# Two-block transformer on one core: branch ahead of the last two experts' down products, two adjoining norms computed together by pieces

## What was changed

The branch now stands behind the gate and up products of expert 31; the down products of experts 30 and 31 and the last `combine` come behind it (`finish`). SyncE issues the first two HGRN tiles behind its branch. `combine` also writes `gained`, H times the gain of the final norm, piece by piece of 512 columns. ScalarE sums the squares of H and of `gained` by pieces. With s the sum of squares of H and g that of `gained`, the factor of both norms together is 1/sqrt(g/D + eps·(s/D + eps)), and it is applied to `gained`. H itself, needed only for later additions, is written behind that from `gained`. One unit is split on ScalarE ahead of the squares instead of four units ahead of the last copy, the next behind the normalised pieces. GpSimd's clears begin behind the last piece of the norm. The general path waits for less and has its buffers elsewhere.

```diff
@@ sp_before, sp_after issues them now
             for n in range(15, NW):
                 sp_weights(n)
-            sp_tile()
-            sp_tile()
@@ act_split
                 elif u >= N1 + 4:
-                    act.wait_ge(*LAST.dve.got("H", 1))
+                    act.wait_ge(*MOE.pe.got("dn", NE - 1, 1))
@@ pe_experts
                 gate_up(e, mid)
-                if e >= 1:
+                if 1 <= e < NE - 1:
                     down(e - 1)
-            turn_hid(NE - 1)
-            down(NE - 1)
-            combine(NE // 4 - 1)
+
+            def finish():
+                down(NE - 2)
+                turn_hid(NE - 1)
+                down(NE - 1)
+                combine(NE // 4 - 1)
+            return finish
@@ act_experts (the loop as in pe_experts)
-            act_warm(ACT.Sqrt)
-            act_split(N1 + 4)
-            down(NE - 1)
+            def finish():
+                act_warm(ACT.Sqrt)
+                down(NE - 2)
+                down(NE - 1)
+            return finish
@@ dve_experts (the loop as in pe_experts)
-            def combine(p_):
+            def combine(p_, last=None):
...
                         dve.tensor_tensor(hs, hs, b_[c_bank(p_, n)][:, :], ALU.add).then_inc(*M.dve.inc("H", p_, n))
+                        if last:
+                            dve.wait_ge(*LD["wrow"].got())
+                            dve.wait_ge(*M.dve.got("H", p_, n))
+                            dve.tensor_tensor(gained[:, t_, 512 * j:512 * j + 512], hs, wrow[:, 512 * j:512 * j + 512],
+                                              ALU.mult).then_inc(*last.dve.inc("G", t_, j))
...
-            turn_hid(NE - 1)
-            dve_split(N1 + 4)
-            down(NE - 1)
-            combine(NE // 4 - 1)
+            def finish():
+                down(NE - 2)
+                turn_hid(NE - 1)
+                down(NE - 1)
+                combine(NE // 4 - 1, LAST)
+            return finish
@@ act_close and dve_close are gone
+        def act_last_norm():
+            S = LAST
+            act_split(N1 + 1)
+
+            def squares(x, src, t, j, col):
+                act.activation(xs3[:, t, 512 * j:512 * j + 512], src[:, t, 512 * j:512 * j + 512], ACT.Square,
+                               accum_out=st[:, col:col + 1]).then_inc(*S.act.inc(x, t, j))
+
+            for t in range(2):
+                for j in range(2):
+                    act.wait_ge(*MOE.dve.got("H", NE // 4 - 1, 2 * t + j))
+                    squares("h", H, t, j, 16 + 2 * t + j)
+                    act.wait_ge(*S.dve.got("G", t, j))
+                    act.wait_ge(*S.act.got("h", t, j))
+                    squares("g", gained, t, j, 8 + 2 * t + j)
+            for t in range(2):
+                act.wait_ge(*S.dve.got("sum", t))
+                act.activation(st[:, 32 + t:33 + t], st[:, 28 + t:29 + t], ACT.Sqrt, bias=st[:, 26 + t:27 + t],
+                               scale=1.0 / D).then_inc(*S.act.inc("root", t))
+
+        def dve_last_norm():
+            S = LAST
+            for t in range(2):
+                dve.wait_ge(*S.act.got("h", t, 1))
+                dve.tensor_tensor(st[:, 24 + t:25 + t], st[:, 16 + 2 * t:17 + 2 * t], st[:, 17 + 2 * t:18 + 2 * t], ALU.add).then_inc(*S.dve.inc("sumH", t))
+                dve.wait_ge(*S.dve.got("sumH", t))
+                dve.tensor_scalar(st[:, 26 + t:27 + t], st[:, 24 + t:25 + t], EPS / D, EPS * EPS, ALU.mult, ALU.add).then_inc(*S.dve.inc("eps", t))
+                dve.wait_ge(*S.act.got("g", t, 1))
+                dve.tensor_tensor(st[:, 28 + t:29 + t], st[:, 8 + 2 * t:9 + 2 * t], st[:, 9 + 2 * t:10 + 2 * t], ALU.add).then_inc(*S.dve.inc("sum", t))
+                dve.wait_ge(*S.act.got("root", t))
+                dve.reciprocal(st[:, t:t + 1], st[:, 32 + t:33 + t]).then_inc(*S.dve.inc("r", t))
+
+        def act_first_out():
+            S = LAST
+            act.wait_ge(*S.dve.got("sumH", 1))
+            act.wait_ge(*EPSV.got("eps"))
+            act.activation(st[:, 36:38], st[:, 24:26], ACT.Sqrt, bias=epst[:, 0:1], scale=1.0 / D).then_inc(*S.act.inc("rootH"))
+            act.wait_ge(*S.dve.got("rH"))
+            for t in range(2):
+                act.wait_ge(*NORM.dve.got(3, "x", 3))
+                act.activation(H[:, t, :], gained[:, t, :], ACT.Copy, scale=st[:, 4 + t:5 + t]).then_inc(*S.act.inc("H", t))
+
+        def dve_first_out():
+            S = LAST
+            dve.wait_ge(*S.act.got("rootH"))
+            dve.reciprocal(st[:, 4:6], st[:, 36:38]).then_inc(*S.dve.inc("rH"))
@@ pool_after
-            pool.wait_ge(*LAST.dve.got("H", 1))
+            pool.wait_ge(*NORM.dve.got(3, "l", 7))
@@ act_hgrn
-            act_norm(3, xs3, "norm_mix_2", 0, [(LAST.dve, ("H", 1))])
+            act_last_norm()
+            act.wait_ge(*LAST.dve.got("r", 1))
+            act_norm_out(3, xs3, gained, "norm_mix_2", 0, lambda: act_split(N1 + 2))
+            act_first_out()
@@ dve_hgrn
-            dve_norm(3, xs3, "norm_mix_2", 0, [(LAST.dve, ("H", 1))])
+            dve_last_norm()
+            dve.wait_ge(*LAST.dve.got("r", 0))
+            dve_norm_out(3, xs3, gained, "norm_mix_2", 0, lambda: dve_split(N1 + 1))
+            dve_first_out()
@@ after
             pool_after()
             sp_after()
+            finish["pe"]()
             pe_hgrn()
...
-            act_close()
+            finish["act"]()
             act_hgrn()
...
-            dve_close()
+            finish["dve"]()
             dve_hgrn()
```

More of the change, by code:

```diff
@@ L397, in layout @@
     wg, wu, wd = (io[n].rearrange("l e k c -> (l e) k c") for n in ("expert_w_gate", "expert_w_up", "expert_w_down"))
-    wbuf = [at(us_at + 16384 * i, [P, 4096], F32, "wf") for i in range(3)]
+    wbuf = [at(o, [P, 4096], F32, "wf") for o in (us_at + 8192, us_at + 32768, split_at)]
     w_items = []
@@ L412, in layout @@
     at_item = {item: n for n, item in enumerate(w_items)}
+    assert {w_slot[n] for n in range(NW - 4, NW)} == {0, 12, 13, 14}
     slot_end = {s: max(n for n in range(NW) if w_slot[n] == s) for s in range(NS)}
@@ L444, in layout @@
     xs3 = at(m.place, [P, 2, D], F32, "xs3")
+    gained = at(region, [P, 2, D], F32, "gained")
     v_, g_, S_, o_ = m.new([P, 2, D]), m.new([P, 8, T]), m.new([P, 8, 3, P]), m.new([P, 8, T])
@@ L487, in layout @@
     FF, ML = [Trio(new, f"ffn{l}") for l in range(2)], Trio(new, "mla")
-    LAST = Trio(new, "first_block")
+    LAST = Trio(new, "last_norm")
     def build(pe, dve, act, sp, pool):
@@ L624, in act_norm, with act_norm_out @@
             act.wait_ge(*S.dve.got(i, "rstd"))
-            if wname is None:
-                return
+            act_norm_out(i, xs, H, wname, w0, between)
+        def act_norm_out(i, xs, src, wname, w0, between=None):
+            S = NORM
             for c in range(4):
-                act.activation(xs[:, 1, 256 * c:256 * c + 256], H[:, 1, 256 * c:256 * c + 256], ACT.Copy,
+                act.activation(xs[:, 1, 256 * c:256 * c + 256], src[:, 1, 256 * c:256 * c + 256], ACT.Copy,
                                scale=st[:, 1:2]).then_inc(*S.act.inc(i, "x", c))
@@ L647, in dve_norm, with dve_norm_out @@
             dve.wait_ge(*S.dve.got(i, "rstd"))
-            if wname is None:
-                return
+            dve_norm_out(i, xs, H, wname, w0, between)
+        def dve_norm_out(i, xs, src, wname, w0, between=None):
+            S = NORM
             for c in range(4):
-                dve.tensor_scalar(xs[:, 0, 256 * c:256 * c + 256], H[:, 0, 256 * c:256 * c + 256], st[:, 0:1], None,
+                dve.tensor_scalar(xs[:, 0, 256 * c:256 * c + 256], src[:, 0, 256 * c:256 * c + 256], st[:, 0:1], None,
                                   ALU.mult).then_inc(*S.dve.inc(i, "x", c))
@@ L1718, in sp_fallback @@
             F = FALL
-            sp.wait_ge(*MOE.dve.got("H", NE // 4 - 1, 3))
-            sp.wait_ge(*MOE.act.got("out", NE - 1, 1))
+            sp.wait_ge(*MOE.dve.got("hid", NE - 1))
             for e in range(NE):
@@ L1726, in sp_fallback @@
                     sp.dma_start(wbuf[j][:, :].rearrange("p (q x) -> p q x", q=4), rows).then_inc(*FW[j].inc(e, by=16))
+            sp.wait_ge(*F.dve.got("H", NE - 1, 3))
         fu = xg[1][:, :, :].rearrange("p (t a) n -> p t (a n)", t=2)
@@ L1733, in pe_fallback @@
             F = FALL
-            pe.wait_ge(*MOE.dve.got("H", NE // 4 - 1, 3))
-            pe.wait_ge(*MOE.act.got("out", NE - 1, 1))
+            pe.wait_ge(*MOE.dve.got("hid", NE - 1))
+            pe.wait_ge(*MOE.act.got("sg", NE - 1))
             pe.wait_ge(*F.dve.got("u"))
@@ L1763, in pe_fallback @@
                     done.then_inc(*F.pe.inc("dn", e, n))
+            pe.wait_ge(*F.dve.got("H", NE - 1, 3))
         def act_fallback():
             F = FALL
-            act.wait_ge(*MOE.dve.got("H", NE // 4 - 1, 3))
+            act.wait_ge(*MOE.dve.got("hid", NE - 1))
             for k in range(8):
@@ L1778, in act_fallback @@
```

(10 more changed lines are left out.)

## The program it belongs to

```python
def first_block(x, ...):                       # DEPTH = 1
    h = x + _hybrid_mixer(_rmsnorm(x, norm_mix_w), ...)
    h = h + _hierarchical_moe(_rmsnorm(h, norm_ffn_w), ...)   # 32 experts, top 2 of one group of 8
    return _rmsnorm(h, norm_final_w)

def second_block(x, ...):
    for layer in range(2):
        h = _rmsnorm_2(x, norm_mix[layer])
        x = x + (_hgrn2_mixer(h, ...) if layer == 0 else _mla_mixer(h, ...))
        x = x + _conv_ffn(_rmsnorm_2(x, norm_ffn[layer]), ...)
    return x

def _rmsnorm(x, w):
    return x * lax.rsqrt(jnp.mean(x * x, axis=-1, keepdims=True) + 1e-6) * w
```

## Baseline

| | before |
|---|---|
| median of 3 runs | 1644.17 us (1643.47 to 1646.41) |
| the profiled execution's own time | 1645.8 us |
| its span | 1644.3 us |
| PE busy | 1415.9 us (86%) |
| DVE busy | 840.1 us (51%) |
| ACT busy | 664.2 us (40%) |
| POOL busy | 10.8 us (1%) |
| chain that ended last | PE 61%, DMA 27%, DVE 6%, ACT 4%, issue 1% |

### One profiled run, no edit

How to read it: one execution, slowest core, us unless ns; L and a number is a source line. 1 busy time by engine, 2 the same in 40 slices (tenths; PEclk the granted TensorE clock), 3 DMA queues, 4 the chain that set the end, 5 groups by cost and what they waited for, 6 DMA issues and landing times.

```text
span 1644.3 us, 26542 instructions
## 1 busy us (share of the span) xinstructions
PE 1415.9 (86%) x11276; PEld 1172.9 (71%) x11276; DVE 840.1 (51%) x1462; ACT 664.2 (40%) x1071; POOL 10.8 (1%) x10
## 2 busy tenths in 40 slices
PE   7999999999786666676666399999999998999998
PEld 7999898999742232333222189979999986889997
DVE  6775552656611111111111367955877767567675
ACT  6444544534421101111000367545555555455553
POOL 1000000000000000000000000000000000000000
PEclk9999999999898988888888689989999987999999
DMA  6544454468799999999999534324565533135553
GB/s 225 167 150 146 128 155 137 145 206 254 278 386 409 409 408 409 409 409 409 409 409 408 198 105 130 100 77 143 170 200 185 178 119 103 56 129 196 184 179 129
DMA packets 206475, 371.97 MB, mean 226 GB/s; under 512 B 6912, under 2 KB 149376, under 8 KB 206352
## 3 DMA queue, kind: packets, MB, share of 16 engines
q1 hardware_dynamic: 206352, 370.21, 62.7%
HBM read 369.14 MB, written 1.05 MB: 225 GB/s over the span
## 4 chain that ended last, share of the span: by engine, by line
PE 61%; DMA 27%; DVE 6%; ACT 4%; issue 1%; SPq 0%; DVEq 0%; ACTq 0%
PE bank L562 16%; PE bank L564 16%; PE bank L563 16%; DMA wu<-in_expert_w_up_dram 12%; DMA wu<-in_expert_w_down_dram 11%; PE bank L714 2%; PE bank L1539 2%; DVE lo L530 2%; DMA raw<-in_hgrn_w_in_dram 2%; ACT hi L519 1%; PE bank L674 1%; PE bank L848 1%; DMA raw<-in_w_in_dram 1%; PE bank L823 1%; PE bank L1592 1%
## 5 line engine op out<-in xcount | busy, mean ns | idle before, releaser
L530 DVE TENSOR_TENSOR lo<-raw,hi 128x1024 fp32r<-128x1024 f32 (+2 forms) x315 | 371.5, 1216 | 210.4 <-ACT hi L519 209.6
L562 PE MATMUL bank<-XH,hi 128*128 128x256 f32 x1416 | 407.3, 288 | 3.4 <-ACT hi L519 1.4
L563 PE MATMUL bank<-XL,hi 128*128 128x256 f32 x1416 | 402.4, 284 | 0.0
L564 PE MATMUL bank<-XH,lo 128*128 128x256 f32 x1416 | 402.1, 284 | 0.0
L519 ACT ACTIVATE hi<-raw 128x1024 fp32r<-128x1024 f32 (+2 forms) x315 | 317.0, 1047 | 60.0 <-PE bank L564 25.5
L562 PEld LDWEIGHTS bank<-XH,hi 128*128 128x128 f32 x1416 | 273.3, 193 | 11.3 <-issue 6.4
L1539 PE MATMUL bank<-wu,xg 128*32 128x256 f32 x2048 | 191.0, 458 | 104.2 <-DMA wu<-in_expert_w_up_dram 75.4
L563 PEld LDWEIGHTS bank<-XL,hi 128*128 128x128 f32 x1416 | 273.3, 193 | 0.8
L564 PEld LDWEIGHTS bank<-XH,lo 128*128 128x128 f32 x1416 | 273.0, 193 | 0.0
L1539 PEld LDWEIGHTS bank<-wu,xg 128*32 128x32 f32 x2048 | 76.1, 126 | 201.4 <-DMA wu<-in_expert_w_up_dram 101.5
L1650 ACT ACTIVATE sg<-bank 64x256 f32<-64x256 f32 x32 | 12.0, 375 | 264.7 <-PE bank L1539 264.7
(11 more groups left out here) (344 smaller groups left out, 2174.4 us busy)
## 6 DMA issues: line engine op xcount, KB each, us to landing
wu<-in_expert_w_gate_dram SPq DMA_DIRECT2D x64, 1024.0 KB, 18.7
wu<-in_expert_w_up_dram SPq DMA_DIRECT2D x64, 1024.0 KB, 18.8
wu<-in_expert_w_down_dram SPq DMA_DIRECT2D x64, 1024.0 KB, 18.7
raw<-in_w_in_dram SPq DMA_DIRECT2D x44, 1024.0 KB, 5.1
raw<-in_ffn_w_up_dram SPq DMA_DIRECT2D x44, 1024.0 KB, 5.3
raw<-in_ffn_w_down_dram SPq DMA_DIRECT2D x22, 1024.0 KB, 5.0
raw<-in_hgrn_w_in_dram SPq DMA_DIRECT2D x16, 1024.0 KB, 5.5
raw<-in_w_branch_ret_dram SPq DMA_DIRECT2D x8, 1024.0 KB, 5.9
```

The source lines that it names most:

```text
L530: dve.tensor_tensor(lo_of(u), v, hi_of(u), ALU.subtract).then_inc(*WL.inc(u))
L562: pe.matmul(dst, first[0], first[1], start=start, stop=False)
L563: pe.matmul(dst, second[0], second[1], start=False, stop=False)
L564: return pe.matmul(dst, third[0], third[1], start=False, stop=stop)
```

## Timing with the edit

The kernel needs nearly the same time, 0.35% less.

The changed kernel took 1638.80 us (median of 9 runs, 1637.84 to 1640.97) against 1644.17 us (median of 9, 1642.62 to 1646.41): a ratio of 0.9965 (95% interval 0.9955 to 0.9975). It is 5.4 us faster, where 14 were forecast, and lies outside the range. The profiled execution took 1638.8 us itself, its span 1637.5 us.

A forecast was written before the change was run, and what follows sets the result against it. The prediction took one serial chain, from the last down product to the HGRN projection's first product, to bound the handover, with weight DMA before it. 7.0 + 2.9 + 5 + 2.4 - 1.3 = 16 us, 2 given back: 1630 us, range 1624 to 1637.

The forecast's parts named there:

- The branch moves under the expert stream: 2.9 us less.: Handover chain: the branch, 2.9 us on the chain, moves under the expert stream, 2.9 us less.
- the thin slack behind it: TensorE at about 911 us: the branch falls there with hardly any slack to the last weights; no size given.
- Whether the weight stream slows these fetches: Slower case, 0.03: branch under full weight DMA costs each engine some 15 us instead of 3, late splits another 6; about 1649.
- With the splits behind the norm, the sums start near 920.8 us: 7.0 less.: Last expert's output: two copies (0.9 us) no longer wait for raw-tile splits; sums start near 920.8 instead of 927.83.
- The sums, with the products with the gain beside them: 1.3 us more.: Sums, 5.4 us at a low clock: products with the gain on VectorE beside them add an estimated 1.3 us.
- Two norms and the gain, 7.6 us, down to 2.6.: 936.93 to 944.54 us: shrinks to the last piece's squares and a few tiny operations, about 2.6; 5 us less.
- The pieces, 6.4 us, down to 4.: Normalised pieces, 944.54 to 950.96 us: with GpSimd's clears behind, about 4 with one split inside; 2.4 us less.
- Sum at the first product: 16 us.: Last down product to first HGRN projection product: 7.0 + 2.9 + 5 + 2.4 - 1.3 = 16 us less.
- I give back 2 us: Tiles three and four wait for late splits, behind the H copies on ScalarE; 2 us of the 16 given back.
- At the second to sixth unit, where the prediction had looked for the wait: HGRN projection: TensorE may wait at these units for late splits; covered by the 2 us given back.

## Looking back

### Why the kernel got 5.4 us faster and not 14

The main cause of the measured gain is the shorter serial chain between the last addition to H and the first product of the HGRN projection: 16.9 us before, 7.6 us after. Of the 16 us that were forecast for this chain and for the freed copies ahead of it, 6.2 reached the end by the traces. Of what was missing, 7.1 us were lost to the branch at its new place and to the late splits together, as a run with both put right showed. Counted from the end of expert 31's hidden product, the first product came at +30.1 us instead of +39.2, and the first recurrence step at +62.7 instead of +68.8; from there to the end all kernels measured need 662.6 to 664.8 us.

- **"The branch moves under the expert stream: 2.9 us less." This step failed.** The branch was counted as one stretch of 2.9 us and as hidden; the prediction named the thin slack behind it, but gave it no term. At its new place TensorE stood still for 3.51 us (2.57 of them on the chain that ended last) and again for 2.70 us, and the last down products ended at +14.2 us, instead of +8.1 before and +6.8 with the branch left out. The last down products could have begun at 917 to 918 us (917.94 before, 916.92 without the branch), 7 us behind the branch, and that was all the room there was. With the general path and the branch left out the changed kernel took 1634.3 us, ratio 0.9931 against 0.9965, 4.8 us less by the traces; the kernel before without its branch took 1638.9 us, ratio 0.9968, 4.9 us less. The branch cost about 5 us at either place: moving it this far won nothing. One expert earlier, its wait cost nothing that shows (1632.7 us, ratio 0.9926; a kernel for inputs that do not take the general path, whose buffers would overlap weights still in use). So its place and not its presence is what costs.
- **Where the wait comes from.** The profile shows instructions arriving by DMA in packets of 16 KB, on a queue that by its times is TensorE's. In the changed kernel one such packet is seen at 911.0 us, at the branch, and TensorE goes on 2.8 us later; one is seen at 916.8 us, 0.3 us after TensorE stops behind 19 products, and it goes on 2.4 us later. With some 60 instructions of dead code, never executed, put in front of the place that the branch jumps to, the second stop vanished. The Trainium skill, "Runtime: NRT & Kernel Launch", section on instruction fetch mechanics, says that a taken branch whose target is not in the window needs a DMA fetch before execution can go on. The trace agrees, with one packet and 2.57 us of the chain at the jump over the general path, and shows that the block behind it can cost as much again. How the first stop divides between this fetch and the reading of the flag was not tested. Removing TensorE's second stop alone won no time, as VectorE then waited 3.15 us at "issue", its copies running freely only 10.4 us after its branch; so the slowest engine counts. Whether the weight stream slows these fetches, as the prediction feared, stays open: with the DMA engines busy TensorE's stretches were 2.57 and 2.70 us, much like VectorE's 2.89 at the old place with them nearly idle, but those 10.4 us of VectorE are longer. Which of the engines' fetches stand behind one another was not tested.
- **"With the splits behind the norm, the sums start near 920.8 us: 7.0 less."** They started at 926.5, 1.3 us earlier than before (0.8 counted from expert 31's hidden product), as the last down products ended 5.5 us late. The mechanism was right: without the branch they started at 919.1.
- **The sums, with the products with the gain beside them: 1.3 us more.** From the start of the sums to the last addition it was 6.2 us before and 7.1 after: 0.9 more.
- **Two norms and the gain, 7.6 us, down to 2.6.** Measured 2.9 us, from the last addition (933.6 us) to the first normalised piece (936.5). Right.
- **The pieces, 6.4 us, down to 4.** Measured 4.7 us (936.5 to 941.3). The four pieces on VectorE took 1.12 us instead of 5.00 with the clears behind them. Right in kind, 0.7 us short.
- **Sum at the first product: 16 us.** Measured 9.1; without the branch 16.6. So the branch, 7.5 us at this landmark, is the whole difference. One thing had no term: the first products ran at a granted clock of 1.00 (2.4 GHz, 0.28 us each), behind 16 turning products in one run, where before they ran at 0.50 (1.2 GHz, 0.42 us each) until 954.6 us, behind turning products with gaps. No run sets apart what that was worth at the end.
- **"I give back 2 us" for the late splits. Right in kind, too small, and looked for at another place.** The third tile was fetched at 944.8 us, behind the norm, and its units reached ScalarE at 950.4 us; 3.1 us of the gain were lost between the first product and the first recurrence step, where the kernel before had tiles in store. Two more units split early, in the gap that the branch had opened, brought 4.8 us at that step and at the end (1635.6 us, ratio 0.9942). At the second to sixth unit, where the prediction had looked for the wait, TensorE hardly waited (0.8 us in all, at the second and third); the late tiles delayed ScalarE and VectorE, whose recurrence steps stand in program order behind their splits, and TensorE waited 5.59 us for the recurrence at 979.8 us.
- **The two corrections do not add.** Without the branch and with the early splits the kernel took 1631.5 us, ratio 0.9926, where the single ones gave 0.9931 and 0.9942; by the traces 7.1 us less than the changed kernel, where each alone gave 4.8. The raw tile lands only at 919.3 us; without the branch the last copies then wait behind its split, and 5.6 us at the first product are given back. The branch one expert earlier together with early splits was not run, so whether 1630 us can be reached stays open.

### What to carry to other kernels

In this kernel the jump over a long piece of code was a wait of two to three us, and twice on TensorE; ScalarE and VectorE stood still behind it too. So ask of each engine how much other waiting it has left behind the branch, not only whether the branch has left the visible chain: 7 us were too few here, and one expert earlier was enough. When splits or fetches are moved behind a chain to shorten it, ask what those early transfers had in store for the stage behind; the bill came some 30 us later, on another engine. Compare traces at several landmarks counted from one anchor, so that what is won at one and lost by the next is seen apart.

### What the runs showed of the hardware that was not expected

- Instructions that are never executed change the time between executed ones: some 60 more in front of the branch's target took away a stop of 2.70 us on TensorE.
- A branch cost ScalarE more than the branch: in the kernel before, 1.28 us for a table load behind it that was not needed without one.
- Four float32 pieces of 256 columns, scaled on VectorE, took 5.00 us while GpSimd was clearing buffers and 1.12 us without. One by one they took 0.97, 1.97, 1.97 and 0.33 us: each of the first three ended 0.15 us behind the end of a clear, and the last ran when no clear was left. By the timeline of the kernel before:

```profile
942.71 2.66 POOL L1834 MEMSET t<- 128x3072 f32 x1 [923.14 <-DVE H L1812]
944.54 0.97 DVE L651 TENSOR_SCALAR xs<-H,st 128x256 f32<-128x256 f32 x1
945.31 1.94 POOL L1835 MEMSET t<- 128x2048 f32 x1
945.43 1.97 DVE L651 TENSOR_SCALAR xs<-H,st 128x256 f32<-128x256 f32 x1
947.20 1.94 POOL L1836 MEMSET t<- 128x2048 f32 x1
947.32 1.97 DVE L651 TENSOR_SCALAR xs<-H,st 128x256 f32<-128x256 f32 x1
```

  The Trainium skill, "SBUF — State Buffer", section "Who interferes with whom", calls the port pair of the two engines an exclusive lock, for which the loser waits the whole instruction. The trace agrees: the first piece waited for the rest of a clear, the next two for a whole one each. A float32 subtraction of 1024 columns from two SBUF operands took 1.20 us beside a clear, as elsewhere.
